# Four sums of hidden blocks, moved from GpSimd to VectorE

## The diff under test

The loop on GpSimd is removed. VectorE forms the same four sums, with the same waits, in a function `kept_sums(p)`, which its program calls at five places: for pair 0 ahead of the t sums of the third kind, for pair 1 behind the first F11 of the mixed pairs, for each later pair at the end of the next pair's turn, for the last pair but one behind the last F11, and for the last pair behind the fourth step of the second product.

```diff
-            def f_sum(name, p, out, a, b, op):
-                nc.gpsimd.tensor_tensor(f_block(out, p), f_block(a, p), f_block(b, p), op).then_inc(f_sums, 1)
...
-            pool.wait_ge(u2_ready, TT)
-            for p in range(PAIRS):
-                f_made(pool, "F11", p)
-                f_made(pool, "F21", p)
-                wait(pool, f_kept["S3"], 16 * p)
-                f_sum("S3", p, "S3", "F11", "F21", ALU.subtract)
-                f_made(pool, "F22", p)
-                pool.wait_ge(f_sums, 4 * p + 1)
-                f_sum("S1", p, "S1", "F21", "F22", ALU.add)
-                pool.wait_ge(f_sums, 4 * p + 2)
-                pool.wait_ge(f_kept["F11"], 16 * (p + 1))
-                f_sum("S2", p, "S2", "S1", "F11", ALU.subtract)
-                f_made(pool, "F12", p)
-                pool.wait_ge(f_sums, 4 * p + 3)
-                wait(pool, f_kept["S4"], 16 * p)
-                f_sum("S4", p, "S4", "F12", "S2", ALU.subtract)
...
+            def kept_sums(p):
+
+                for k, (name, a, b, op) in enumerate((("S3", "F11", "F21", ALU.subtract), ("S1", "F21", "F22", ALU.add),
+                                                      ("S2", "S1", "F11", ALU.subtract),
+                                                      ("S4", "F12", "S2", ALU.subtract))):
+                    if name == "S3":
+                        f_made(dve, "F11", p)
+                        f_made(dve, "F21", p)
+                        wait(dve, f_kept["S3"], 16 * p)
+                    elif name == "S1":
+                        f_made(dve, "F22", p)
+                    elif name == "S2":
+                        dve.wait_ge(f_kept["F11"], 16 * (p + 1))
+                    else:
+                        f_made(dve, "F12", p)
+                        wait(dve, f_kept["S4"], 16 * p)
+                    wait(dve, f_sums, 4 * p + k)
+                    vec.tensor_tensor(f_block(name, p), f_block(a, p), f_block(b, p), op).then_inc(f_sums, 1)
...
             w1_lo(3)
+            kept_sums(0)
             for k in range(2):
                 t_sum(2, k)
...
                     f21(p - 1)
                     f11(p)
+                    kept_sums(p - 1)
                     for n in range(2):
                         step_lo(n)
                     break
                 f11(p)
                 if p == PAIR0:
+                    kept_sums(1)
                     for k in range(2):
                         t_sum(4, k)
                     t_lo(4)
...
                 s3_lo(p + 1)
+                if p > PAIR0:
+                    kept_sums(p - 1)
...
                 step_lo(n)
                 m, k = divmod(n, STEPS)
+                if n == 3:
+                    kept_sums(PAIRS - 1)
```

## The computation

```python
def reference(x, ..., w_ff1, w_ff2):
    h = x
    ...
        u = rmsnorm(h, norm_g[l, 2])
        f = jnp.square(jax.nn.relu(u @ w_ff1[l])) @ w_ff2[l]
        h = h + rmsnorm(f, norm_g[l, 3])
    return h
```

## The kernel as it stood

| what | value |
| --- | --- |
| time, median of 3 runs | 1455.98 us (1452.33 to 1456.01) |
| profiled execution: its time, its span | 1457.76 us, 1456.0 us |
| TensorE (PE) busy | 1397.9 us, 96% |
| VectorE (DVE) busy | 923.6 us, 63% |
| ScalarE (ACT) busy | 567.3 us, 39% |
| GpSimd (POOL) busy | 110.7 us, 8%, nearly all of it in 832 to 1139 us |
| granted clock of TensorE, mean | 0.992 |

### Its profile

The page is one execution under the profiler, slowest core; times in us unless marked ns, Lnnn a source line. Parts: engine busy times, 40 slices in busy tenths (PEclk is TensorE's granted clock), DMA queues, the critical chain, the costliest instruction groups (busy, mean ns, idle before and its releaser), DMA issues.

```text
span 1456.0 us, 17061 instructions
## 1 busy us (share of the span) xinstructions
PE 1397.9 (96%) x6281; PEld 1134.0 (78%) x6281; DVE 923.6 (63%) x1306; ACT 567.3 (39%) x871; POOL 110.7 (8%) x73
## 2 busy tenths in 40 slices
PE   5999999999999999999999989999999899999997
PEld 4777768786777777878788877888888688888886
DVE  6386567838656674146545698677664577765576
ACT  5344433534444354210234343333332344444453
POOL 0000000000000000000000042333333100000000
PEclk9999999999999999999999999999999999999999
DMA  4211111110111112244552145444444973336333
GB/s 164 58 29 51 37 44 44 44 43 29 58 30 42 58 51 72 95 152 148 177 186 75 44 149 154 152 160 159 153 149 153 393 251 98 99 101 210 97 113 130
DMA packets 141431, 161.96 MB, mean 111 GB/s; under 512 B 6781, under 2 KB 88890, under 8 KB 141242
## 3 DMA queue, kind: packets, MB, share of 16 engines
q1 hardware_dynamic: 135360, 148.40, 31.4%
q10 hardware_dynamic: 6010, 12.75, 2.3%
HBM read 114.98 MB, written 46.14 MB: 111 GB/s over the span
## 4 chain that ended last, share of the span: by engine, by line
PE 78%; DVE 10%; issue 4%; ACT 4%; DMA 3%; SPq 0%; ACTq 0%; DVEq 0%
PE psum L709 38%; PE psum L888 17%; PE psum L949 16%; PE psum L779 2%; DMA f_raw<-f_scratch 2%; PE psum L764 1%; PE psum L877 1%; PE psum L768 1%; DVE t_sum L1661 1%; DVE op L1748 1%; DVE v L1872 1%; DVE act_lo L1387 1%; DMA xn<-in_x 1%; DVE op L1745 1%; PE psum L791 0%
## 5 line engine op out<-in xcount | busy, mean ns | idle before, releaser
L949 PE MATMUL psum<-op 128*128 128x512 f32 x1344 | 309.2, 392 | 5.5 <-DVE op L1748 5.4
L949 PEld LDWEIGHTS psum<-op 128*128 128x128 f32 x1344 | 254.1, 189 | 60.6 <-issue 7.6
L709 PE MATMUL psum<-act_hi,w_hi 128*128 128x512 f32 x640 | 258.4, 404 | 5.4 <-DVE q_stack L1467 3.1
L709 PE MATMUL psum<-act_hi,w_lo 128*128 128x512 f32 x640 | 250.9, 392 | 0.0
L709 PE MATMUL psum<-act_lo,w_hi 128*128 128x512 f32 x640 | 250.3, 391 | 0.0
L709 PEld LDWEIGHTS psum<-act_hi,w_hi 128*128 128x128 f32 x640 | 120.9, 189 | 35.9 <-issue 12.5
L709 PEld LDWEIGHTS psum<-act_lo,w_hi 128*128 128x128 f32 x640 | 121.0, 189 | 25.6 <-issue 1.9
L709 PEld LDWEIGHTS psum<-act_hi,w_lo 128*128 128x128 f32 x640 | 120.6, 188 | 25.8
L1745 DVE TENSOR_TENSOR op<-v,op 128x512 fp32r<-128x512 f32 x112 | 77.3, 690 | 74.1 <-ACT op L1250 74.1
L1250 ACT ACTIVATE op<-v 128x512 fp32r<-128x512 f32 x112 | 70.5, 629 | 124.0 <-DVE v L1765 66.8
L1393 DVE TENSOR_TENSOR w_lo<-w_raw,w_hi 128x1024 fp32r<-128x1024 f32 x52 | 65.1, 1252 | 83.5 <-ACT w_hi L991 81.6
(11 more groups left out here) (218 smaller groups left out, 2469.5 us busy)
## 6 DMA issues: line engine op xcount, KB each, us to landing
f_raw<-f_scratch SPq DMA_DIRECT2D x112, 256.0 KB, 2.7
w_raw<-in_w_in SPq DMA_DIRECT2D x40, 512.0 KB
w_raw<-in_w_ff SPq DMA_DIRECT2D x32, 512.0 KB, 5.0
f_scratch<-f_out SPq DMA_DIRECT2D x56, 256.0 KB, 2.3
v<-in_w_ff SPq DMA_DIRECT2D x6, 2048.0 KB, 10.5
gates_scratch<-staging ACTq DMA_DIRECT2D x32, 256.0 KB, 2.0
gate_in<-gates_scratch SPq DMA_DIRECT2D x16, 512.0 KB, 4.2
f_scratch<-staging SPq DMA_DIRECT2D x30, 256.0 KB, 2.2
```

Of the source, the lines that this page charges most:

```text
L709: mm = nc.tensor.matmul(bank, stat(a, kt), moving(b, kt), start=(n == 0), stop=(n == len(terms) - 1))
L949: mm = nc.tensor.matmul(psum[:, (X_BANK, Z_BANK)[m % 2][t]], op[n % SLOTS][:, 2 + a, token_cols(t)], op[n % SLOTS][:, b], start=(m in (0, ...
```

## Timing with the edit

Slower: a run takes 0.74% more time than it did.

| what | before | after |
| --- | --- | --- |
| time, median (4 runs each) | 1455.99 us | 1466.01 us (1465.17 to 1467.16) |
| ratio to before, 95% interval | | 1.0074 (1.0055 to 1.0093) |
| profiled execution: time, span | 1457.76 us, 1456.0 us | 1465.74 us, 1463.9 us |
| VectorE busy | 923.6 us | 926.2 us |
| GpSimd busy | 110.7 us | 3.4 us |

A forecast was written before the change was run, and what follows sets the result against it. The prediction took TensorE to set the pace in the middle, with VectorE's chain deciding the start and transfers the end. It summed 0 us at the start and 4 us at the end to 1460 us, range 1454 to 1466 us.

The forecast's parts named there:

- the term of the end: At the end, the late stores and load of v were to cost 4 us, after part of the shift is absorbed.
- Four more passes per pair fit into VectorE's slack in the steady pairs: Middle of the feed-forward part: four more passes of about 0.69 us each fit into slack, and TensorE should not notice.
- The start comes out even: At the start, gains from silent GpSimd and costs of added sums and slow matmuls were to come to zero.
- the two parts that it named: At the start: VectorE's chain net about -1 us, and some slow matmuls because the idle before the second wait grows.
- The load of v is issued 5.3 us later: At the end, this load waits behind the last but one pair's stores until 1127.2 us, 5.3 us later.
- Part of that shift is absorbed: In the transfer-bound stretch at the end, some of the 5.3 us shift vanishes, leaving a loss of 4 us.
- fewer bytes queue in front: At the end, the reason given for absorbing part of the shift, in a chain with 5.44 and 12.57 us DMA waits.
- The last pair's sums, behind the fourth step, delay the next f load as well: At the end, the last pair's sums also delay the next f load; counted within the 4 us, no size of its own.
- both at about 1 us: At the start, a net gain of about 1 us on VectorE's chain, cancelled by slow matmuls to zero.

## Looking back

### Why the prediction was wrong

It foresaw 1460 us, with a range of 1454 to 1466, and found both the place of the loss and the delay that starts it. It failed in taking part of that delay to be absorbed, and so made the term of the end, 4 us, too small: it measured 6.7.

**The main cause.** Four sums of the last pair but one were put behind the last pair's F11. On SyncE's DMA queue the stores of these sums stand ahead of the first load of v, the weights of the second product, and the queue issues one after the other in program order. So that load was issued at 1128.87 us, behind the last of the stores at 1128.37, in place of 1121.87, and the DMA engines idled before it. When only the two loads were put ahead of the stores, with all sums still on VectorE and in the same order, the kernel took 1458.5 us in place of 1466.0 (before: 1456.8 beside it). When instead GpSimd kept all sums but began this one pair's only after that F11, it took 1466.3 us. The engine that forms the sums does not decide; the moment at which the queue gets past their stores does. By these medians the order on the queue makes 7.5 us of the loss; the 1.7 us that stay with the loads first are at the edge of what the runs resolve (ratio to before 0.9999 to 1.0024).

**Four more passes per pair fit into VectorE's slack in the steady pairs.** Right. From 900 to 1118 us TensorE was busy for 218.00 of 218 us before and after.

**The start comes out even.** Right, by the two parts that it named. Counted from the last low part of the activations ahead of the changed code (it starts at 823.84 us before, 825.06 after), TensorE's last restart of the start phase came after 58.87 us before and 56.90 after (at 882.71 and 881.96), 2.0 us sooner: with GpSimd silent, VectorE's passes no longer stretch from 0.69 to 1.67 us, and that outweighs eight sums on the same chain. But TensorE, which had waited 4.9 and 1.5 us, now waits 6.1 us in one piece there, and comes back at half its clock. These are windows of the changed kernel (TensorE's granted clock is the third figure from the end):

```profile
876.00:882.00 6.00, 0.04 (x1) 0.04 (x1) 3.99 (x5) 3.54 (x4) 0.00 (x0) 0.82 0.52 144
882.00:885.00 3.00, 3.00 (x7) 2.42 (x8) 2.85 (x4) 2.81 (x4) 0.00 (x0) 0.50 0.00 0
885.00:888.00 3.00, 3.00 (x11) 2.37 (x11) 2.93 (x5) 0.80 (x2) 0.00 (x0) 0.73 0.62 177
```

Before, the wait ahead of this restart was 1.46 us, and the clock stayed at 1.00 behind it. The slow matmuls stood behind the earlier wait of 4.9 us there:

```profile
868.00:872.00 4.00, 3.52 (x9) 2.73 (x10) 3.93 (x6) 0.00 (x0) 0.00 (x0) 0.59 0.00 0
...
882.00:885.00 3.00, 2.29 (x10) 1.91 (x11) 2.85 (x4) 3.00 (x6) 0.00 (x0) 1.00 0.00 0
885.00:888.00 3.00, 3.00 (x15) 2.49 (x14) 2.93 (x5) 1.79 (x3) 0.84 (x1) 1.00 0.31 80
```

There they cost nothing, as the chain of waits runs through VectorE and ScalarE up to the restart at 882.71 us. From the restart to the last F11 (its start: 1122.46 us before, 1123.87 after) the changed kernel takes 241.91 us against 239.75: 2.2 us lost. The two clock figures give as much (an estimate: 3 us at 0.50 and 3 us at 0.73 are 2.3 us), and no wait of TensorE stands in between. Together +0.2 us.

On what GpSimd costs VectorE, the Trainium skill, in "SBUF — State Buffer", section "SBUF: two separate sides", says that the two share a port pair under an exclusive lock, which a VectorE operation with two inputs in SBUF needs as well: whichever starts first holds it for its whole instruction, while the other blocks. The traces agree: the same two-input subtraction took 1.67 us beside GpSimd and 0.69 us without.

**The load of v is issued 5.3 us later.** Right, nearly. Counted from the last F11's start, the load was issued at -0.6 us before and at +5.0 us after, 5.6 us later.

**Part of that shift is absorbed, so that the end loses 4 us.** This step failed. Nothing was absorbed. The second product loads its blocks F and sums back from the scratch tensor, as f blocks; the sixth of them, the one that TensorE's last wait in this stretch hangs on, landed 30.0 us after the last F11's start before and 36.8 us after, 6.7 us later. The reason stands in the length of the stretch itself:

| kernel | issue of v, from the last F11's start | v issued to sixth f block landed | that landing, from the last F11's start |
| --- | --- | --- | --- |
| before | -0.6 us | 30.6 us | 30.0 us |
| changed | +5.0 us | 31.8 us | 36.8 us |
| one pair's sums ahead of the last F11 | -0.4 us | 31.1 us | 30.7 us |
| the last pair's sums earlier as well | -0.4 us | 31.8 us | 31.3 us |
| GpSimd, this one pair late | +7.4 us | 30.2 us | 37.6 us |
| v ahead of the stores on the queue | -2.8 us | 34.4 us | 31.6 us |

In the first five rows the stretch lasts 30 to 32 us whenever it begins, because the DMA engines are full in nearly all of it and much the same bytes have to pass: 11.75 MB before and 11.71 MB in the changed kernel, 11.5 to 12.2 in the five. These are windows of the kernel before (DMA share and GB/s are the last two figures):

```profile
1128.00:1134.00 6.00, 5.32 (x24) 4.09 (x23) 3.79 (x6) 2.81 (x6) 1.90 (x2) 1.00 1.05 401
...
1146.00:1152.00 6.00, 4.34 (x12) 3.20 (x12) 1.29 (x2) 1.15 (x2) 0.00 (x0) 0.72 1.05 392
1152.00:1158.00 6.00, 4.21 (x13) 3.24 (x13) 4.82 (x8) 3.75 (x7) 0.00 (x0) 0.78 1.05 387
```

From 1128 to 1158 us the share is 1.04 to 1.05, at 387 to 402 GB/s. The prediction took the 12.57 us wait of the chain for a place where lateness could vanish, as "fewer bytes queue in front". But the bytes in front are the same ones, only later; the DMA engines' idle time ahead of them (share 0.00 and 0.19 from 1116 to 1128 us, against 0.41 and 0.96) can't be had back. The last row differs, since there the stores of the last pair but one stand behind the first loads of v and so inside the stretch: 12.62 MB passed in it, at 367 GB/s on average.

The Trainium skill, in "DMA: Bandwidth & Descriptors", section "Specifications", gives about 358 GB/s as one core's limit from its memory, as half of what two cores have together, and 435 GB/s as the ceiling of the fabric. The trace moved 387 to 402 GB/s there, over the first figure and under the second; this kernel runs on one core.

**The last pair's sums, behind the fourth step, delay the next f load as well.** They do. Once the other pair's sums are out of the way, it costs nothing that shows: with both moved ahead in place of the others alone, the ratio to before went from 1.0018 (1.0006 to 1.0030) to 1.0009 (0.9995 to 1.0022), and the sixth f block landed no sooner. In the changed kernel itself it may cost up to about 1 us, an estimate from the rates that follow. There the f load was issued at 1151.05 us, and just before it the DMA engines were not quite full:

```profile
1146.00:1152.00 6.00, 6.00 (x28) 4.95 (x28) 4.68 (x8) 0.63 (x1) 0.00 (x0) 1.00 0.93 347
```

Over the whole stretch this kernel moved its bytes at 369 GB/s on average, against 384 before, and that makes the stretch 1.2 us longer. With the last pair's sums alone moved, the changed kernel was not run.

**The sum.** In the profiles the changed kernel is 7.9 us longer: 1.2 us are there already at 825 us, ahead of all changed work, 0.2 come from the start and 6.7 from the end, and behind TensorE's restart at 1162.17 us (1154.02 before) it is 0.25 us shorter. The medians lie 10.0 us apart, as the profiled execution of before, at 1457.76 us, was 1.8 us above its median and that of after 0.3 below. The 1.2 us stand there in full at 118 us, where both kernels still run the same program: one ScalarE step (`ACT L1057` before, `ACT L1036` after) starts at 117.39 us before and at 118.69 after. TensorE's granted clock was 0.84 from 30 to 45 us and 0.93 from 45 to 60 in the changed kernel, and 1.00 in both before. Of the four variants, the two with such a dip were as late and the two without were not, and one of these has no sum on GpSimd (it reached the last F11 at 1122.45 us, before at 1122.46). So these 1.2 us are not the work of the sums; whether the dip comes with the execution or with the kernel stays open, as each kernel has one trace.

### What to carry to other kernels

Before work is moved to another engine, look at what stands behind its output on a queue that issues in order: here stores that waited for their data held the loads behind them back by 5.6 us, while the DMA engines had nearly nothing to do. Those loads opened a stretch in which the DMA engines were full, and the whole delay went into the time. So keep a late store out of the way of such loads, by forming its data in an earlier gap or by issuing the loads first; each took back most of the loss here. A long wait for DMA in the chain is no slack by itself: look at the DMA share during it, which here was 1.05.

### What was not expected of the hardware

The length of the full stretch, from the first load of v to the sixth f block, hardly depended on when it began: 30.2 to 31.8 us over starts 8 us apart, counted from the same event. And the whole gain at the start from a silent GpSimd, 2.0 us, was lost again, 2.2 us, where the prediction had put both at about 1 us: the matmuls after a 6.1 us wait began at a granted clock of 0.50 (1.2 GHz), where the wait of 1.46 us before had left it at 1.00 (2.4 GHz).
